# Two attention layers: low parts of queries and keys moved to later steps, and the stick mask taken out of the matmuls

## The edit

Two things are changed in `attention`.

First, the split. `high_queries(h)` stays in iteration N = 8m - 2 on ACT; `low_queries(h)` on DVE now comes in iteration N + 2. The two key parts of a group, until now right behind the queries, come one per iteration: on ACT in N + 1 and N + 2, on DVE in N + 3 and N + 4. This holds for both layers.

Second, the mask of layer 0. PE's mask product is left out there (FoX keeps it). The scan's second operation becomes a maximum with `skip`, which is 1 at masked places of the diagonal block and 0 elsewhere; sigmoid(-z) is at most 1, so the running product stays 1 until the first unmasked place. Since sigmoid(z) is no longer 0 at masked places, POOL multiplies the diagonal block of `rows` by a 0/1 triangle first. It starts on a new signal behind ACT's first sigmoid, and its second product waits for the first and for the scan.

```diff
+            def queries_at(N):
+                h = (N + 3) // ST + 1
+                return [h] if (N + 3) % ST == 1 and 2 <= h < NH else []
+            def keys_at(N):
+                return [(h // HG + 1, j) for j in range(2) for h in queries_at(N - 1 - j)
+                        if h % HG == 1 and h // HG >= 1 and h // HG + 1 < NKV]
@@ PE, scores @@
-                        nc.tensor.matmul(out[:, i * P:(i + 1) * P], ident_q[:, :], mask_q[:, :], start=False, stop=True,
-                                         skip_group_check=True).then_inc(s_z, 1)
+                        if fox:
+                            last = nc.tensor.matmul(out[:, i * P:(i + 1) * P], ident_q[:, :], mask_q[:, :], start=False, stop=True,
+                                                    skip_group_check=True)
+                        last.then_inc(s_z, 1)
@@ DVE, read_scores @@
-                                                         zero[:, 0:L], 1.0, ALU.mult, ALU.add).then_inc(s_read, 1)
+                                                         skip[:, 0:L], 1.0, ALU.mult, ALU.max).then_inc(s_read, 1)
@@ DVE, setup @@
-                        nc.vector.memset(zero[:, :], 0.0).then_inc(s_once, 1)
+                        nc.vector.memset(skip[:, P:SEQ], 0.0).then_inc(s_once, 1)
-                        nc.vector.tensor_scalar(mask_q[:, :], tri_strict[:, :], -1.0, -NEG, ALU.add, ALU.mult).then_inc(s_once, 1)
+                        nc.vector.tensor_scalar(skip[:, 0:P], tri_strict[:, P - 1::-1], -1.0, -1.0, ALU.add, ALU.mult).then_inc(s_once, 1)
@@ DVE, loop @@
-                        if heads_prepared_at(N) is not None:
-                            prepare(heads_prepared_at(N))
+                        for h in queries_at(N - 2):
+                            low_queries(h)
+                        for g, j in keys_at(N - 2):
+                            low_keys(g, j)
@@ ACT, mid @@
-                        nc.scalar.activation(rows[N % ROWS][:, 0:L], z, ACT.Sigmoid)
+                        nc.scalar.activation(rows[N % ROWS][:, 0:L], z, ACT.Sigmoid).then_inc(s_sig, 1)
@@ ACT, loop @@
-                        if heads_prepared_at(N) is not None:
-                            prepare(heads_prepared_at(N))
+                        for h in queries_at(N):
+                            high_queries(h)
                             if fox:
-                                load_decay(heads_prepared_at(N))
+                                load_decay(h)
+                        for g, j in keys_at(N):
+                            high_keys(g, j)
@@ POOL @@
-                            pool.wait_ge(s_mid, N + 1)
+                            pool.wait_ge(s_sig, N + 1)
+                            nc.gpsimd.tensor_tensor(rows[N % ROWS][:, L - P:L], rows[N % ROWS][:, L - P:L], tri_strict[:, :],
+                                                    ALU.mult).then_inc(s_diag, 1)
+                            pool.wait_ge(s_diag, N + 1)
                             pool.wait_ge(s_read, N + 1)
```

More of the change, by code:

```diff
@@ L1122, in attention @@
                 keep = [tile(f"keep{j}", [P, SEQ + 1], end=W) for j in range(PB)]
-                zero = tile("zero", [P, SEQ], end=W)
+                skip = tile("skip", [P, SEQ], end=W)
             wt = [at(f"wt0_{l}", [P, PAIR_COLS], R2 + 2 * TILE), tile("wt1", [P, PAIR_COLS], end=W)]
@@ L1263, in scores @@
                             for keys in (k_hi, k_lo):
-                                nc.tensor.matmul(out[:, c0:c1], q, keys[:, h // HG % 2, c0:c1],
-                                                 start=(keys is k_hi), stop=(keys is k_lo))
-                        nc.tensor.matmul(out[:, i * P:(i + 1) * P], ident_q[:, :], mask_q[:, :], start=False, stop=True,
-                                         skip_group_check=True).then_inc(s_z, 1)
+                                last = nc.tensor.matmul(out[:, c0:c1], q, keys[:, h // HG % 2, c0:c1],
+                                                        start=(keys is k_hi), stop=(keys is k_lo))
+                        if fox:
+                            last = nc.tensor.matmul(out[:, i * P:(i + 1) * P], ident_q[:, :], mask_q[:, :], start=False, stop=True,
+                                                    skip_group_check=True)
+                        last.then_inc(s_z, 1)
                     def bank_free(g):
@@ L1429, in step, with low_keys @@
                         dve.wait_ge(s_cd, done[0])
[L1431 to L1435, removed]
+                    def low_keys(g, j):
+                        side = (g, 1 - g)[j]
+                        dve.wait_ge(s_khi, 2 * g + 1 + j)
+                        nc.vector.tensor_tensor(k_lo[half(side), g % 2, :], kvT[half(g), g // 2, 0:SEQ],
+                                                k_hi[half(g), g % 2, :].bitcast(F32),
+                                                ALU.subtract).then_inc(s_k, 1)
                     def low_queries(h):
@@ L1604, in _ @@
                     low_queries(1)
-                    low_keys(1)
+                    low_keys(1, 0)
+                    low_keys(1, 1)
                     read_scores(1)
@@ L1641, in _, with high_keys @@
                 def _(act):
-                    def high_keys(g):
+                    def high_keys(g, j):
                         if g >= 2:
                             act.wait_ge(s_z, HG * ST * (g - 1))
-                        for side in (g, 1 - g):
-                            nc.scalar.activation(k_hi[half(side), g % 2, :], kvT[half(g), g // 2, 0:SEQ], ACT.Copy).then_inc(s_khi, 1)
+                        side = (g, 1 - g)[j]
+                        nc.scalar.activation(k_hi[half(side), g % 2, :], kvT[half(g), g // 2, 0:SEQ], ACT.Copy).then_inc(s_khi, 1)
                     def high_queries(h):
@@ L1728, in _ @@
                         load_decay(1)
-                    high_keys(0)
+                    high_keys(0, 0)
+                    high_keys(0, 1)
                     high_queries(0)
                     high_queries(1)
-                    high_keys(1)
+                    high_keys(1, 0)
+                    high_keys(1, 1)
                     for N in range(2 if fox else 3):
```

14 lines of the change are left out of this document (3 added, 11 removed).

## The computation

```
# layer 0, stick-breaking
past = key_pos[None, :] < pos[:, None]
log_keep = where(past, log_sigmoid(-z), 0.0)
log_between = cumsum(log_keep, reverse=True) - log_keep
w = where(past, exp(log_sigmoid(z) + log_between), 0.0);  o = w @ v
# layer 1, FoX
p = softmax(where(key_pos <= pos, z + cum[pos] - cum[key], -inf));  o = p @ v
```

## Baseline

| | |
|---|---|
| median of 3 runs | 3057.64 us (3056.03 to 3059.42) |
| profiled execution | 3055.04 us |
| its span | 3053.3 us |
| mean granted clock of PE | 0.953 |
| busy: PE, DVE, ACT, POOL | 2764.3, 1422.3, 965.8, 888.0 us |
| stick attention | from about 195 to 645 us of the span |
| FoX attention | from about 1683 to 2125 us |

### One profiled run, no edit

The page is one execution under the profiler, slowest core; times in us unless marked ns, Lnnn a source line. Parts: engine busy times, 40 slices in busy tenths (PEclk is TensorE's granted clock), DMA queues, the critical chain, the costliest instruction groups (busy, mean ns, idle before and its releaser), DMA issues. The chain is left out here.

```text
span 3053.3 us, 49656 instructions
## 1 busy us (share of the span) xinstructions
PE 2764.3 (91%) x19062; PEld 2579.8 (84%) x19062; DVE 1422.3 (47%) x2053; ACT 965.8 (32%) x1421; POOL 888.0 (29%) x415
## 2 busy tenths in 40 slices
PE   6988877889999999999999788787999999999994
PEld 5976655679999999999989566565999999999994
DVE  5145566654433343333541555765443334334436
ACT  3037775552111112111310566454321111111111
POOL 2213333341222232232211444455222322222220
PEclk8989988899999999999999899898999999999997
DMA  2112212321111111111111333143111111111101
GB/s 102 56 47 82 79 30 88 108 70 55 43 42 41 41 49 47 55 41 56 33 47 39 101 97 103 54 137 96 56 42 56 43 54 41 41 41 41 55 28 56
DMA packets 177555, 182.69 MB, mean 60 GB/s; under 512 B 31927, under 2 KB 167569, under 8 KB 177334
## 3 DMA queue, kind: packets, MB, share of 16 engines
q1 hardware_dynamic: 175086, 172.14, 18.1%
q10 hardware_dynamic: 2304, 8.39, 0.8%
HBM read 171.67 MB, written 8.99 MB: 59 GB/s over the span
## 5 line engine op out<-in xcount | busy, mean ns | idle before, releaser
L334 PE MATMUL psum<-x_hi,w_hi 128*128 128x344 f32 x2688 | 578.5, 324 | 4.2 <-issue 2.7
L334 PE MATMUL psum<-x_lo,w_hi 128*128 128x344 f32 x2688 | 571.8, 321 | 0.0
L334 PE MATMUL psum<-x_hi,w_lo 128*128 128x344 f32 x2688 | 569.3, 320 | 0.0
L334 PEld LDWEIGHTS psum<-x_hi,w_hi 128*128 128x128 f32 x2688 | 452.0, 189 | 7.5 <-issue 4.7
L334 PEld LDWEIGHTS psum<-x_lo,w_hi 128*128 128x128 f32 x2688 | 456.2, 190 | 0.0
L334 PEld LDWEIGHTS psum<-x_hi,w_lo 128*128 128x128 f32 x2688 | 449.8, 188 | 0.0
L867 DVE TENSOR_TENSOR xT<-psum,xT 128x1032 f32<-128x1032 f32 x176 | 216.9, 1232 | 285.4 <-PE psum L334 285.4
L713 POOL TENSOR_TENSOR w_lo<-raw,w_hi 128x2048 fp32r<-128x2048 f32 x44 | 203.5, 4624 | 418.8 <-ACT w_hi L709 418.8
L854 POOL TENSOR_TENSOR act_lo<-gate,act_hi 128x1032 fp32r<-128x1032 f32 x44 | 106.2, 2414 | 717.3 <-ACT act_hi L825 717.3
L1762 POOL TENSOR_SCALAR rows<-rows,stat 128x128 f32<-128x128 f32 (+7 forms) x128 | 219.7, 1723 | 263.3 <-DVE stat L1474 263.3
L1769 POOL TENSOR_TENSOR rows<-rows,keep 128x128 f32<-128x128 f32 (+7 forms) x128 | 154.6, 1214 | 337.0 <-DVE keep L1457 330.7
(11 more groups left out here) (213 smaller groups left out, 4176.3 us busy)
## 6 DMA issues: line engine op xcount, KB each, us to landing
kpage<-in_cache_k_dram SPq DMA_DIRECT2D x256, 128.0 KB, 2.0
vpage<-in_cache_v_dram SPq DMA_DIRECT2D x256, 128.0 KB, 2.0
raw<-in_ffn_w_a_dram SPq DMA_DIRECT2D x22, 1024.0 KB, 5.1
raw<-in_ffn_w_b_dram SPq DMA_DIRECT2D x22, 1024.0 KB, 5.0
raw<-in_ffn_w_down_dram SPq DMA_DIRECT2D x22, 1024.0 KB, 4.8
raw<-in_w_qkv_dram SPq DMA_DIRECT2D x10, 1024.0 KB, 4.9
ncum<-ncum_scratch ACTq DMA_DIRECT2D x16, 512.0 KB, 4.0
raw<-in_w_o_dram SPq DMA_DIRECT2D x6, 1024.0 KB, 4.9
```

The costliest lines, as they stand in the source:

```text
L334: last = nc.tensor.matmul(out[:, c, 0:NG], w[:, k, cols], r(k)[:, c * NG:(c + 1) * NG], start=(k == 0 and part == 0), stop=(k == kt - 1 an ...
```

## Forecast, written ahead of the run

PE was taken to be full except for holes at head switches, made by DVE's low query parts and followed by a lower clock. Terms 20.3 + 23 + 5 + 12.8 - 4 - 3 + 12 = 66 us gave 2989 us; range 2945 to 3036.

## Measured

Change in run time: -1.8%.

Before: 3058.53 us (median of 4 runs). The change: 3003.66 us (median of 4 runs). The ratio is 0.9821, with a 95% interval of 0.9804 to 0.9838: 54.9 us faster, where 66 were forecast. That is inside the range and on the right side, but the pieces did not come out where the sum had put them.

The account below looks back on a forecast made before the run.

Parts of the forecast that it names:

- Low queries, stick heads 1 to 7: Stick heads that also turn page keys: less PE idle and a higher clock, 23 us, bounds nothing and 28.7.
- Low queries, stick heads 9 to 14: Each of these six stick heads falls from 24.14 us to the last head's 20.75: 20.3 us gained.
- Head 8: Stick head 8: its scan of 1024 no longer waits behind the query part and two low key parts; 5 us gained.
- Mask: Stick layer: 128 PE mask products dropped, 0.10 us each, 12.8 us gained; bounds 7.7 to 19.2.
- POOL's diagonal product at nothing: Stick layer: POOL's 128 new products, 52 us of work, are covered by the second sigmoid and scan, costing nothing.
- Lock of the low queries: Fourteen stick heads: DVE's low part stands still during POOL's product, 0.3 us late each; 4 us given back, bounds 0 and 20.
- Moved key parts: Stick layer: four moved low key parts stand behind scans whose POOL product runs too; 3 us given back.
- FoX heads 1 to 7: PE's 3.27 us wait for DVE's page-score copies shrinks: 12 us gained, half of the 23 us bound.
- FoX heads 10 to 14: Nothing gained: the low part, blocked by POOL's product, comes about 0.7 us a head late, eating the earlier reduction's gain.
- All covers hold: Rival: nothing blocks, every head goes like its layer's last; 104.5 us gained, 2950 us; chance 0.20.
- The page-key half is bound by ACT: Rival: ACT limits heads 1 to 7, so only stick heads 9 to 14 and the mask gain; 3034 us; chance 0.15.

Follow-up runs that it names:

- moves alone: The change's moved low parts with the old stick-layer mask (PE product, scan with addition), without quick loads: ratio 0.9839 to the kernel before.
- quick loads: SP reads eight page numbers with one load instead of one each: 0.9731 on the full change, 0.9980 on the kernel before, both against the kernel before.
- moves alone and quick loads: Moved low parts with the old stick-layer mask, plus SP reading eight page numbers with one load: ratio 0.9734 to the kernel before.

## Review

### Why the prediction was right or wrong

The total came within 11 us of the forecast, and that is partly luck: by the table, stick heads 8 and 9 to 14 and FoX heads 1 to 7 together brought 26 us less than they should have, and stick heads 1 to 7, FoX heads 8 to 14 and work that isn't touched some 15 us more. Term by term:

- *Low queries, stick heads 1 to 7 (23 us):* right in kind, mis-sized. The moves alone bring 205.82 - 177.32 = 28.5 us, the top of my bounds (28.7), and that is after head 4's key parts (2.9 us) are paid. I had kept a fifth back for waits on ACT; the clock rose to 1.00, and PE's waits for ACT stayed at 4.4 us in the change (4.2 before).
- *Low queries, stick heads 9 to 14 (20.3 us):* right in three heads, too high as a sum. Heads 10, 11 and 14 take 20.01, 20.56 and 19.79 us, the 20.5 foretold. Head 12 takes 25.24, because PE waits 3.0 us for a value page that SP had not started in time and the clock falls to 0.86; with quick loads it takes 20.44. Heads 9 and 13 (22.89 and 23.43) have stalls of their own, for the decode's weights and sums (0.6 us in head 9, 2.3 in head 13), and a lower clock (0.85 and 0.93). I had stretched the last head's time over six heads that are not alike. The clock came to 0.94, not 0.97. With the moves alone and quick loads the six heads take 127.28 us, 17.6 us less than before, at 0.97.
- *Head 8 (5 us):* failed. I counted the scan of 1024 as the end of the matter. The key parts that leave it come back further on in the same head, the first of them held up to 2.38 us and ahead of an output (L1493) for which PE then waits 1.8 us, and even without them head 8 would have gained 2.6 us only (42.11 against 44.74). DVE in head 8 of the change:

```profile
419.46 2.38 DVE L1442 TENSOR_TENSOR k_lo<-kvT,k_hi 64x1024 fp32r<-64x1024 f32 x1
421.76 0.41 DVE L1493 TENSOR_TENSOR oT<-psum,oT 64x256 f32<-64x256 f32 x1
```

- *Mask (12.8 us):* mis-sized. PE's price was right at my lower bound, 0.063 us a product, but I had counted all of it as time. In stick heads 1 to 7 only 0.04 of it is on the path; the times give 4.9 us without quick loads and 1 us with them, the latter within their noise. The scan with a maximum takes 2.02 us for 896, as with the addition.
- *POOL's diagonal product at nothing:* right; not even a second one costs anything that shows.
- *Lock of the low queries (4 us):* right in kind, too high. The 0.3 us are there in five heads of fourteen, 10 to 14, which makes 1.3 us; in the others the scan of 896 is not late at all.
- *Moved key parts (3 us for four):* mis-sized, 2.9 us a pair, 5.8 for the four.
- *FoX heads 1 to 7 (12 us):* the step that failed most. I wrote that "ACT's queue is not shortened" and never looked at SP's. DVE's wait did go, and with quick loads it is worth 22.2 us; without them all of it went into waiting for pages.
- *FoX heads 10 to 14 (nothing):* failed, they gained 5.0 us. I had let the low part be blocked until POOL's product of 1024 ended, which no row showed for a product with one operand. It is not, as the rows below show. The gain lies in heads 11, 12 and 13 (2.7, 1.7 and 2.5 us); head 10 stays, and head 14 takes 2.0 us longer.

Of the rivals, "All covers hold" was right on stick heads 1 to 7 and on the size of FoX's stall, "The page-key half is bound by ACT" named the right half of FoX and the wrong engine. No rival named SP.

### What to carry over

Before pricing a stall that a change removes, look for the queue that never waits in that stretch, and multiply its cycle by its items: 128 x 1.63 = 209 us, in a train whose last page starts 8.3 us before the stretch of 201.55 ends, would have shown that next to nothing could be won there. A queue of loads that uses other stalls to keep up, as that of the value pages in the stick layer, turns into the bound when they go, and its own price per item (here 0.58 us of 1.63 for reading a page number) is then the next thing to cut. What an instruction costs its engine is not what its removal brings: read that per head from a stretch, not from the gap between two starts.

### What the runs showed of the hardware

POOL's products with two operands in SBUF and DVE's with two exclude each other: in stick heads 1 to 14 the low queries one step later all take 2.19 to 2.39 us instead of 1.22, and end 1.1 us after POOL's product in the rows above. FoX's product has one large operand, and there the same instruction went through in the middle of it. From the change, head 12 of FoX:

```profile
1979.29 2.84 POOL L1769 TENSOR_SCALAR rows<-rows,stat 128x1024 f32<-128x1024 f32 x1 [2.46 <-DVE stat L1478]
...
1979.80 1.67 DVE L1448 TENSOR_TENSOR queries<-qT,queries 64x1024 fp32r<-64x1024 f32 x1
...
1981.51 0.16 DVE L1478 RECIPROCAL stat<-stat 128x1 f32<-128x1 f32 x1
1981.59 1.07 DVE L1470 CUSTOM_DVE_ANT_0 rows<-psum,ncum 128x896 f32<-128x896 f32 x1
```

The low part takes 1.67 us instead of 1.22 and is done 0.66 us before the product of 1024, which takes 2.84 us in every head, with and without a low part beside it. The other heads show that the low part is held at first and not slowed throughout: issued 0.51 us behind the product it takes 1.67 us, issued 0.71 us behind it 1.48, and both end 2.2 us after the product's start; issued 1.2 to 1.3 us behind it, in two heads, it takes its plain 1.22. So, as an estimate from these rows, about the first 1.0 us of the product's 2.84 (2.2 - 1.22) keeps DVE out. The Trainium skill, SBUF — State Buffer, section "Who interferes with whom", has a DVE instruction with two SBUF inputs contend with a GpSimd instruction that reads SBUF, and the loser stand still for the whole instruction. The stick rows agree with that (2.38 us); the FoX rows do not. That this is why FoX heads 10 to 14 gained 5.0 us fits, but was not tried by itself.
